# Clearing semaphores in runs, and five other edits at the seams of a 24-stage kernel

## The chip, the cores and the metric

The kernel runs on one core of one Trainium2 chip. The time is the device time of one execution in microseconds, median of three runs.

## The reference, cut to what matters

Two blocks of two layers each transform 256 rows of 1024 values. In the first block a layer is a mixer of four attentions, then a layer of 16,384 single-neuron experts; in the second it is a mixer (gated delta rule, or dilated attention) and a feed-forward net. Every sublayer is preceded by a norm modulated by rows computed from `c`, and its result is weighed by a gate row.

```python
def modulate(x, shift, scale):
    return layer_norm(x) * (1.0 + scale[:, None, :]) + shift[:, None, :]
...
    c_act = jax.nn.silu(c)
    for l in range(DEPTH):
        mod = c_act @ ada_w[l] + ada_b[l]
        sh_mix, sc_mix, g_mix, sh_ffn, sc_ffn, g_ffn = jnp.split(mod, 6, axis=-1)
        u = modulate(x, sh_mix, sc_mix)
        ...
        branches = (o_a, o_b, o_c, o_d)
        ...
        y = merged @ w_out[l]
        x = layer_norm(DN_ALPHA * x + g_mix[:, None, :] * y, ln1_g[l], ln1_b[l])
        u = modulate(x, sh_ffn, sc_ffn)
        y = peer_ffn(u, peer_wq[l], peer_keys[l], peer_u[l], peer_v[l])
        x = layer_norm(DN_ALPHA * x + g_ffn[:, None, :] * y, ln2_g[l], ln2_b[l])
    return x
...
        y = even_mixer(...) or odd_mixer(...)
        x = x + g_m * y
        hf = rms_norm_2(x, norm_ffn[i]) * (1.0 + sc_f) + sh_f
        x = x + g_f * conv_ffn(hf, ffn_w_up[i], ffn_conv_w[i], ffn_conv_b[i], ffn_w_down[i])
```

## The kernel before

All 256 rows stay in SBUF as two blocks of 128 (`x`), and the program is a chain of 24 stages. At the end of a stage GpSimd clears the stage's semaphores one by one, and a barrier of all engines follows. Matrix products run as three products of high and low parts (`Parts`): ScalarE writes the high part, VectorE the low one. Five kinds of stage end with a joined norm (`TurnedNorm`): statistics, normalised rows, transposes on TensorE, scale and shift of each half on ScalarE and VectorE, the split into parts, and some products on TensorE that nobody reads (`stay_awake`). The first stage computes the first modulation itself, half of it on VectorE from wide column blocks and half on TensorE as products with one column. In attention 16 steps are pipelined over the engines; VectorE copies the transposed probabilities of a step out of PSUM.

Of the kernel before, what the change touches and what calls it, by code (L numbers as in the profile page):

```python
# [15 lines left out]
P = 128  # L16
D = 1024
T = 256
# [238 lines left out]
class TurnedNorm:  # L257
# [3 lines left out]
    def __init__(self, s, g, x, row, gain_cols, uP, uT, u, banks):  # L261
# [16 lines left out]
        self.turned, self.uT_vector, self.uT_act, self.hi_done = (s.sem("norm_turned"), s.sem("norm_uT_vector"),  # L278
                                                                  s.sem("norm_uT_act"), s.sem("norm_hi_done"))
# [68 lines left out]
    def half_on_vector(self, dve, b):  # L348
        dve.wait_ge(self.turned, 2 * b + 1)
        for k in range(0, 4):  # L350
            ins = dve.tensor_scalar(self.uT[:, k, b * P:(b + 1) * P], self.ps[:, b, k], self.scale[:, k:k + 1], self.cols[:, k:k + 1],
                                    ALU.mult, ALU.add)
        ins.then_inc(self.uT_vector, 1)

    def half_on_act(self, act, b):
        act.wait_ge(self.turned, 2 * b + 2)
        act.wait_ge(self.cols_done, 1)
        for k in range(4, KD):
            ins = act.activation(self.uT[:, k, b * P:(b + 1) * P], self.ps[:, b, k], ACT.Identity, bias=self.cols[:, k:k + 1],
                                 scale=self.scale[:, k:k + 1])  # L360
        ins.then_inc(self.uT_act, 1)

    def high(self, act, b):
        for h, done in enumerate((self.uT_vector, self.uT_act)):
            act.wait_ge(done, b + 1)
            at = (slice(None), slice(h * 4, h * 4 + 4), slice(b * P, (b + 1) * P))
            self.uP.write_hi(act, at, self.uT[at]).then_inc(self.hi_done, 1)
# [8 lines left out]
def first_norm(nc, name, g, consts, c_all, x_in, ada_w, ada_b, x, uP, memory, ahead):  # L376
# [5 lines left out]
    WIDE, SLIM, HK = 512, 256, KD // 2  # L382
    SLIMS = D // SLIM
    with stage(nc, name) as s:
        c16 = s.sb("c16", [P, 2, KD])
        room = Room(memory[0])
        slim = [room.tile(KD, SLIM) for _ in range(SLIMS)]
        wide = [Room(memory[1]).tile(KD, WIDE), s.sb("wide", [P, KD, WIDE])[:]]
# [6 lines left out]
        ps_w = s.ps("ps_w", [P, 512])  # L395
        norm = TurnedNorm(s, g, x, None, None, uP, s.sb("uT", [P, KD, T]), u, ps[:])
        c_in, ident_in, iota_in, bias_in, x_in_done = s.sem("c_in"), s.sem("ident_in"), s.sem("iota_in"), s.sem("bias_in"), s.sem("x_in")
        slim_in = [s.sem(f"slim_in{j}") for j in range(SLIMS)]
        wide_in = [s.sem(f"wide_in{j}") for j in range(4)]
# [3 lines left out]
        with nc.Block() as block:  # L403
            @block.sync
            def _(sync):
                def load_wide(j):
                    v, h = divmod(j, 2)
                    at = slice(h * HK, (h + 1) * HK)
                    sync.dma_start(wide[v][:, at], w[:, at, v * WIDE:(v + 1) * WIDE]).then_inc(wide_in[j], 16)
# [12 lines left out]
            def _(pe):  # L422
                def slim_products(j):
                    pe.wait_ge(slim_in[j], 16)
                    for c in range(SLIM // P):
                        at = KD + j * (SLIM // P) + c
                        for k in range(KD):
                            mm = pe.matmul(ps_c[:, at:at + 1], slim[j][:, k, c * P:(c + 1) * P], g.silu[:, 0, k:k + 1],
                                           start=k == 0, stop=k == KD - 1)
                    return mm  # L430
# [13 lines left out]
                slim_products(0)  # L444
                slim_products(1)
                norm.turn(pe, 0, False)
                wide_sums(0)
                slim_products(2)
                norm.turn(pe, 1, False)
                slim_products(3)  # L450
                wide_sums(1).then_inc(sums_done, 1)
                stay_awake(pe, ps_w[:, 0:T], g.ident[:], x[:, 0, 0:T], 7)

            @block.scalar
            def _(act):
# [8 lines left out]
                norm.half_on_act(act, 0)  # L464
                norm.high(act, 0)
                norm.half_on_act(act, 1)
                norm.high(act, 1)

            @block.vector
            def _(dve):  # L470
                link = Chain(dve, link_v)

                def add_up(j):
                    v, h = divmod(j, 2)
                    dve.wait_ge(wide_in[j], 16)
# [27 lines left out]
                for b in range(TB):  # L503
                    norm.half_on_vector(dve, b)
# [253 lines left out]
def attend(nc, name, g, proj, qsw, mq, mkv, kcat, out, masks, nat_rows, sink_row, lams_rows, lam_init, subln_row, outP, then_load):  # L758
# [5 lines left out]
    NS, PER_KIND = len(STEPS), 4  # L764

# [39 lines left out]
    with stage(nc, name) as s:  # L805
# [34 lines left out]
        pT_done, pv_done, out_done = s.sem("pT_done"), s.sem("pv_done"), s.sem("out_done")  # L840
        dss_done, droot_done = s.sem("dss_done"), s.sem("droot_done")
# [8 lines left out]
        with nc.Block() as block:  # L850
# [28 lines left out]
            def _(pe):  # L879
# [30 lines left out]
                def turn_probs(i):  # L910
                    pe.wait_ge(exp_done, i + 1)
                    if i >= 1:
                        pe.wait_ge(pT_done, i)
                    for t in range(4):
# [5 lines left out]
                def weigh(i):  # L920
                    kind, h = STEPS[i]
                    dv = P if kind == "diff" else 64
                    pe.wait_ge(pT_done, i + 1)
                    if i >= 1:
                        pe.wait_ge(out_done, i)
# [43 lines left out]
            def _(act):  # L969
# [26 lines left out]

                def late_out(i):
# [6 lines left out]
                for i in range(NS + WEIGH):  # L1004
                    if i < NS:
                        turn_copy(i)
                    if EXPS <= i < NS + EXPS:
                        exps(i - EXPS)
                    if i == EXPS:
# [14 lines left out]
            def _(dve):  # L1024
# [41 lines left out]
                def probs_copy(i):  # L1066
# [3 lines left out]
                    dve.tensor_copy(pT[:, i % 2], ps_p[:]).then_inc(pT_done, 1)  # L1070
# [267 lines left out]
class Residual:  # L1338


    def __init__(self, s, x, y, gate_row, g_row, b_row, room=None):
# [9 lines left out]
    def load(self, sync):  # L1351
        sync.dma_start(self.gate[:], row_of(self.gate_row)).then_inc(self.gate_in, 16)
        sync.dma_start(self.g[:], row_of(self.rows[0])).then_inc(self.rows_in, 16)
# [6 lines left out]
    def weigh(self, dve, link, b, h):  # L1360
        at = slice(h * 512, (h + 1) * 512)
        r = self.r[:, b, at]
        dve.wait_ge(self.gate_in, 16)
# [8 lines left out]
    def centre(self, dve, link, b):  # L1372
        dve.wait_ge(self.rows_in, 32)
# [39 lines left out]
def turn_project_norm(nc, name, g, src, pre, x, gate_row, ln_rows, row, gain_cols, uP, uT, ahead, room=None, spare=None):  # L1413
# [5 lines left out]
    with stage(nc, name) as s:  # L1419
# [17 lines left out]
        with nc.Block() as block:  # L1437
# [8 lines left out]
            def _(pe):  # L1446
# [21 lines left out]
                stay_awake(pe, y[:, 0, 0:T], g.ident[:], x[:, 0, 0:T], 7)  # L1468

            @block.scalar  # L1470
            def _(act):
# [22 lines left out]
                norm.half_on_act(act, 0)  # L1494
                norm.root(act, 1)
                norm.high(act, 0)
                norm.half_on_act(act, 1)
                norm.high(act, 1)

            @block.vector  # L1500
            def _(dve):
# [48 lines left out]
def choose_and_gate(nc, name, g, uT, pre, keys, slotT, us, kept, table, room, then_load):  # L1550
# [19 lines left out]
    with stage(nc, name) as s:  # L1570
# [30 lines left out]
        e_done, e_kept = s.sem("e_done"), s.sem("e_kept")  # L1601
# [7 lines left out]
        with nc.Block() as block:  # L1609
# [79 lines left out]
            def _(act):  # L1689
# [40 lines left out]

                for n in range(PEER_G):
# [25 lines left out]
            def _(dve):  # L1757
# [22 lines left out]

                for n in range(PEER_G):
# [53 lines left out]
def experts(nc, name, uP, table, kept, sources, pre_v, y, silu, ada, mods, spread):  # L1835
# [10 lines left out]
    with stage(nc, name) as s:  # L1846
# [22 lines left out]
        v_hi, v_split, v_used = s.sem("v_hi"), s.sem("v_split"), s.sem("v_used")  # L1869
        gelu_done, gated, w_hi, w_split = s.sem("gelu_done"), s.sem("gated"), s.sem("w_hi"), s.sem("w_split")  # L1870
# [22 lines left out]
        with nc.Block() as block:  # L1893
            @block.sync
            def _(sync):
# [14 lines left out]
                rounds(sync, loads)  # L1910

# [148 lines left out]
def residual_norm_turn(nc, name, g, x, y, gate_row, ln_rows, row, gain_cols, uP, uT, ahead):  # L2060

    with stage(nc, name) as s:
        if uT is None:
            uT = s.sb("uT", [P, KD, T])
        res = Residual(s, x, y, gate_row, *ln_rows)
# [3 lines left out]
        with nc.Block() as block:  # L2069
# [8 lines left out]
            def _(pe):  # L2078
# [3 lines left out]
                stay_awake(pe, y[:, 0, 0:T], g.ident[:], x[:, 0, 0:T], 7)  # L2082

            @block.scalar
            def _(act):
# [5 lines left out]
                norm.half_on_act(act, 0)  # L2091
                norm.high(act, 0)
                norm.half_on_act(act, 1)
# [3 lines left out]
            def _(dve):  # L2097
# [13 lines left out]
                norm.half_on_vector(dve, 0)  # L2111
# [830 lines left out]
def conv_ffn(nc, name, g, hP, pre, pre_d, taps_d, bias_d, x, gate_row, following=None):  # L2942
# [8 lines left out]
    with stage(nc, name) as s:  # L2951
# [48 lines left out]
        with nc.Block() as block:  # L3000
# [24 lines left out]
            def _(pe):  # L3025
# [22 lines left out]
                if norm:  # L3048
# [3 lines left out]
                    stay_awake(pe, y[:, 0, 0:T], g.ident[:], x[:, 0, 0:T], 7)  # L3052

            @block.scalar
            def _(act):
# [28 lines left out]
                if norm:  # L3084
# [3 lines left out]
                    norm.half_on_act(act, 0)  # L3088
                    norm.high(act, 0)
                    norm.half_on_act(act, 1)  # L3090
# [3 lines left out]
            def _(dve):  # L3094
# [52 lines left out]
                if norm:  # L3147
                    norm.half_on_vector(dve, 0)
                    norm.second_rows(dve, link)
                    norm.low(dve, 0)  # L3150
                    norm.half_on_vector(dve, 1)
# [17 lines left out]
def first_mixer(nc, g, a, l, x, uP, mod, start, following):  # L3169
    with ExitStack() as stack:  # L3170
        merged = stack.enter_context(nc.sbuf_tensor(f"merged{l}", [P, TB, D], F32))
        with ExitStack() as middle:
# [6 lines left out]
            with ExitStack() as inner:  # L3179
# [8 lines left out]
                with ExitStack() as first:  # L3188
# [14 lines left out]
                              (a["ln1_g"][l], a["ln1_b"][l]), *following(), Room(turns[:]), outP)  # L3203


def expert_layer(nc, g, a, l, x, uP, spread, mod, start, summing):
    with ExitStack() as stack:
# [6 lines left out]
        def following():  # L3214
            uT = choice.enter_context(nc.sbuf_tensor(f"choice_uT{l}", [P, KD, T], F32, side="right"))
            query0 = choice.enter_context(nc.sbuf_tensor(f"query0_{l}", [P, KD, P], F32, side="right"))
            wq = Ahead(nc, choice, f"wq{l}", [[P, KD, P]], 4, query_weights, [[query0]])
            chosen_from.extend((uT, wq))
            return a["mods"][l][FFN_COLS:FFN_COLS + 2 * D], None, uP, uT, [lambda sync: wq.load(sync, 0, 0, query_weights)]
        first_mixer(nc, g, a, l, x, uP, mod, start, following)  # L3220
        uT, wq = chosen_from
        slotT = stack.enter_context(nc.sbuf_tensor(f"slotT{l}", [P, 3, T], F32))
        with ExitStack() as inner:
            kept = inner.enter_context(nc.sbuf_tensor(f"kept{l}", [P, EARLY, T], F32))
# [9 lines left out]
            choose_and_gate(nc, f"choose{l}", g, uT, wq, keys, slotT, us, kept, table, room, vs.first)  # L3234
            choice.close()
            y = summing.enter_context(nc.psum_tensor(f"expert_y{l}", [P, TB, D], F32))
            experts(nc, f"experts{l}", uP, table, kept, up_weights, vs, y, g.silu, (a["ada_w_all"], a["ada_b_all"]), a["mods"], spread)
    return y
# [46 lines left out]
def two_blocks(nc, a, out):  # L3285
# [3 lines left out]
    with ExitStack() as stack:  # L3289
# [8 lines left out]
        y = None  # L3298
        for l in range(DEPTH):
# [9 lines left out]
            def end_experts(done, row, gain_cols, uT, ahead):  # L3309
                residual_norm_turn(nc, f"ffn_out{done}", g, x, y, a["mods"][done][FFN_GATE:FFN_GATE + D],  # L3310
# [3 lines left out]
            y = expert_layer(nc, g, a, l, x, uP, spreads[l], mod, start, summing)  # L3314
# [146 lines left out]
```

## Time and profile before

| | before |
|---|---|
| median of 3 runs (lowest to highest) | 3705.65 us (3697.76 to 3712.69) |
| profiled execution | 3707.12 us, span 3705.4 us |
| granted TensorE clock, mean of the span | 0.965 |
| TensorE products busy | 3416.9 us (92%) |
| VectorE busy | 2606.5 us (70%) |
| ScalarE busy | 1772.1 us (48%) |
| GpSimd busy | 225.4 us (6%) |
| DMA | 637.36 MB, mean 172 GB/s |

The busy shares are averages over 24 stages that are limited by different engines. Semaphore and register instructions are not counted as busy. Time in which no engine works therefore shows only as idle time of all of them: between the last instruction of one stage and the first of the next.

### The profile page before, as it was taken

To read this page: it belongs to the slowest core of one execution; us is meant where nothing else is said; L and a number is where in the kernel's file an instruction comes from. 1 tells how busy PE (TensorE), PEld (TensorE's weight loads), DVE (VectorE), ACT (ScalarE), POOL (GpSimd) and SP (SyncE) were. 2 spreads that over 40 slices of the span, in tenths; PEclk is the share of its full clock that TensorE was granted. 3 is DMA by queue.
4 is the path that set the end of the run, shared out by engine and by line. 5 is a ranking of instruction groups with operands and counts; after the bars stand their busy time and mean duration, and the time that the engine had idled before them with its cause. 6 is when DMAs were issued, how large, how long until landed. Compare 5 with 4: busy or idle time off the path is not lost. (4 is left out here: it accounts for less than half of the span.)

```text
span 3705.4 us, 60894 instructions
## 1 busy us (share of the span) xinstructions
PE 3416.9 (92%) x19966; PEld 3013.4 (81%) x19966; DVE 2606.5 (70%) x5145; ACT 1772.1 (48%) x3303; POOL 225.4 (6%) x106
## 2 busy tenths in 40 slices
PE   8989899899999978889799999999978799898898
PEld 7877777789998978878687899898967698787797
DVE  4478769778887876576689777787756566445665
ACT  2354327755555544444239555555533354444353
POOL 0011000001011100100000001110102000001000
PEclk9999999999999999999999999999989899899999
DMA  6327432377777765246231677777751244452252
GB/s 232 109 59 285 159 126 80 103 235 251 256 246 240 250 222 160 69 152 235 93 118 35 208 256 240 243 249 253 235 171 64 92 175 166 141 188 87 101 191 107
DMA packets 258417, 637.36 MB, mean 172 GB/s; under 512 B 39144, under 2 KB 70376, under 8 KB 252096
## 3 DMA queue, kind: packets, MB, share of 16 engines
q1 hardware_dynamic: 219700, 560.42, 45.6%
q10 hardware_dynamic: 38540, 74.68, 5.9%
q8 instruction: 99, 1.62, 0.2%
q14 instruction: 78, 0.64, 0.1%
HBM read 633.88 MB, written 1.14 MB: 171 GB/s over the span
## 5 line engine op out<-in xcount | busy, mean ns | idle before, releaser
L154 PE MATMUL experts_ps_h<-uP_hi,experts_u_hi 128*128 128x256 f32 x1728 | 489.5, 283 | 4.0 <-DVE experts_u_lo L142 3.8
L156 PE MATMUL experts_ps_h<-uP_hi,experts_u_lo 128*128 128x256 f32 x1728 | 489.1, 283 | 0.0
L155 PE MATMUL experts_ps_h<-uP_lo,experts_u_hi 128*128 128x256 f32 x1728 | 489.0, 283 | 0.0
L142 DVE TENSOR_TENSOR experts_u_lo<-kept,experts_u_hi 128x512 fp32r<-128x512 f32 x432 | 353.9, 835 | 150.4 <-ACT experts_u_hi L139 138.2
L139 ACT ACTIVATE experts_u_hi<-kept 128x512 fp32r<-128x512 f32 x432 | 268.6, 630 | 346.7 <-PE experts_ps_h L156 275.9
L142 DVE TENSOR_TENSOR experts_v_lo<-u_w,experts_v_hi 128x512 fp32r<-128x512 f32 x432 | 298.4, 691 | 86.3 <-ACT experts_v_hi L139 79.6
L154 PEld LDWEIGHTS experts_ps_h<-uP_hi,experts_u_hi 128*128 128x128 f32 x1728 | 330.7, 191 | 18.3 <-DVE experts_u_lo L142 10.2
L154 PE MATMUL expert_y<-experts_v_hi,experts_w_hi 128*128 128x512 f32 x864 | 339.2, 393 | 1.1 <-DVE experts_w_lo L142 1.1
L155 PE MATMUL expert_y<-experts_v_lo,experts_w_hi 128*128 128x512 f32 x864 | 338.8, 392 | 0.0
L155 PEld LDWEIGHTS experts_ps_h<-uP_lo,experts_u_hi 128*128 128x128 f32 x1728 | 330.8, 191 | 7.7
L139 ACT ACTIVATE experts_v_hi<-u_w 128x512 fp32r<-128x512 f32 x432 | 271.6, 629 | 135.9 <-PE expert_y L156 135.2
L156 PE MATMUL expert_y<-experts_v_hi,experts_w_lo 128*128 128x512 f32 x864 | 336.1, 389 | 0.0
L156 PEld LDWEIGHTS experts_ps_h<-uP_hi,experts_u_lo 128*128 128x128 f32 x1728 | 330.8, 191 | 0.0
L240 POOL PARTITION_ALL_REDUCE kept<-kept x35 | 122.2, 3492 | 1831.9 <-DVE kept L234 1831.9
L234 DVE SCALAR_TENSOR_TENSOR kept<-kept,silu 128x512 f32<-128x512 f32 x280 | 209.8, 749 | 11.0 <-DMA kept<-in_ada_w_all 5.8
L154 PE MATMUL ffn_ps_u<-uP_hi,ffn_up_hi 128*128 128x256 f32 x704 | 201.0, 286 | 5.0 <-DVE ffn_up_lo L142 4.9
L155 PE MATMUL ffn_ps_u<-uP_lo,ffn_up_hi 128*128 128x256 f32 x704 | 200.4, 285 | 0.0
L156 PE MATMUL ffn_ps_u<-uP_hi,ffn_up_lo 128*128 128x256 f32 x704 | 200.4, 285 | 0.0
L156 PEld LDWEIGHTS expert_y<-experts_v_hi,experts_w_lo 128*128 128x128 f32 x864 | 162.3, 188 | 35.3
L154 PEld LDWEIGHTS expert_y<-experts_v_hi,experts_w_hi 128*128 128x128 f32 x864 | 163.1, 189 | 30.2 <-DVE experts_w_lo L142 2.0
L155 PEld LDWEIGHTS expert_y<-experts_v_lo,experts_w_hi 128*128 128x128 f32 x864 | 163.1, 189 | 25.7
L1831 DVE TENSOR_SCALAR choose_col<-iota,slotT 128x128 f32<-128x128 f32 x512 | 163.9, 342 | 6.5 <-PE choose_ps_q L1669 5.9
(630 smaller groups left out, 8154.0 us busy)
## 6 DMA issues: line engine op xcount, KB each, us to landing
u_w<-in_peer_v SPq DMA_DIRECT2D x256, 512.0 KB, 4.4
kept<-in_peer_u SPq DMA_DIRECT2D x216, 512.0 KB
kept<-in_ada_w_all ACTq DMA_DIRECT2D x140, 512.0 KB, 5.3
up_w<-in_ffn_w_up SPq DMA_DIRECT2D x44, 1024.0 KB, 5.6
up_w<-in_od_w_in SPq DMA_DIRECT2D x36, 1024.0 KB, 5.2
in_w<-in_w_in SPq DMA_DIRECT2D x48, 752.0 KB, 4.4
turns<-in_w_gate SPq DMA_DIRECT2D x32, 1024.0 KB, 6.0
down_w<-in_ffn_w_down SPq DMA_DIRECT2D x44, 512.0 KB, 3.4
```

The costliest lines, as they stand in the source:

```text
L139: return act.activation(self.hi[at], value, ACT.Copy)
L142: return dve.tensor_tensor(self.lo[at], value, self.hi[at].bitcast(F32), ALU.subtract)
L154: pe.matmul(out, left.hi[left_at], right.hi[right_at], start=start, stop=False, skip_group_check=skip)
L155: pe.matmul(out, left.hi[left_at], right.lo[right_at], start=False, stop=False, skip_group_check=skip)
L156: return pe.matmul(out, left.lo[left_at], right.hi[right_at], start=False, stop=stop, skip_group_check=skip)
L234: dve.scalar_tensor_tensor(out=self.acc[:], in0=self.w[:, q % 2, v], scalar=self.silu[:, m // 2, k:k + 1], in1=self.acc[:] if k else self. ...
L240: pool.partition_all_reduce(self.total, self.acc[:], P, REDUCE.add).then_inc(self.summed, 1)
L1831: ins = dve.tensor_scalar(col[:, n % 2, v], g.iota[:], slotT[:, 1, at], slotT[:, 2, at], ALU.is_equal, ALU.mult)
```

## The change

Six edits are made together. (1) A stage's semaphores are cleared by one instruction for each run of neighbouring numbers. (2) In the first stage the columns 1024 to 2047 of the modulation are loaded as two blocks of 512 columns, like the first 1024; TensorE multiplies `silu` as the stationary column with 512 moving columns, ScalarE copies the resulting row, and four small products turn it into columns. (3) In the joined norms `stay_awake` has 2 calls instead of 7 (none in the first stage), and the second half of block 1 goes to VectorE before the low parts; after a mixer ScalarE takes both halves of block 0. (4) Ahead of the choice of experts the norm no longer writes the parts; the choice stage writes them before its first own work on ScalarE and VectorE. (5) The gate row and the gain row of the norm after the experts are loaded at the end of the experts stage, into the buffer `kept`, which lives on. (6) In attention VectorE copies one half of the transposed probabilities and ScalarE the other.

```diff
+def runs_of(sems):
+    numbers = sorted({sem.num for sem in sems})
+    firsts = [n for n in numbers if n - 1 not in numbers]
+    lasts = [n for n in numbers if n + 1 not in numbers]
+    return [range(first, last + 1) for first, last in zip(firsts, lasts)]
...
-        for sem in s.sems:
-            nc.gpsimd.sem_clear(sem)
+        for run in runs_of(s.sems):
+            nc.gpsimd.sem_clear(run)
         nc.all_engine_barrier()
...
-                for j in range(SLIMS):
-                    load_wide(j)
-                    sync.dma_start(slim[j], w[:, :, D + j * SLIM:D + (j + 1) * SLIM]).then_inc(slim_in[j], 16)
+                for j in range(2):
+                    for h in range(2):
+                        load_wide(ON_VECTOR[j], h)
+                        load_wide(ON_TENSOR[j], h)
...
-                def slim_products(j):
-                    pe.wait_ge(slim_in[j], 16)
-                    for c in range(SLIM // P):
-                        at = KD + j * (SLIM // P) + c
-                        for k in range(KD):
-                            mm = pe.matmul(ps_c[:, at:at + 1], slim[j][:, k, c * P:(c + 1) * P], g.silu[:, 0, k:k + 1],
-                                           start=k == 0, stop=k == KD - 1)
+                def row_products(j, h):
+                    v = ON_TENSOR[j]
+                    pe.wait_ge(wide_in[v][h], 16)
+                    for k in range(h * HK, (h + 1) * HK):
+                        mm = pe.matmul(ps_r[0:1, j], g.silu[:, 0, k:k + 1], wide[v][:, k], start=k == 0, stop=k == KD - 1)
+                    if h:
+                        mm.then_inc(row_summed, 1)
+
+                def turn_row(j):
+                    pe.wait_ge(row_done, j + 1)
+                    for c in range(WIDE // P):
+                        at = ON_TENSOR[j] * (WIDE // P) + c
+                        mm = pe.matmul(ps_c[:, at:at + 1], row[:, j, c * P:(c + 1) * P], ones[0:1, :], start=True, stop=True)
                     return mm
...
-                slim_products(0)
-                slim_products(1)
+                row_products(0, 0)
+                row_products(0, 1)
                 norm.turn(pe, 0, False)
                 wide_sums(0)
-                slim_products(2)
+                turn_row(0)
+                row_products(1, 0)
                 norm.turn(pe, 1, False)
-                slim_products(3)
-                wide_sums(1).then_inc(sums_done, 1)
-                stay_awake(pe, ps_w[:, 0:T], g.ident[:], x[:, 0, 0:T], 7)
+                wide_sums(1)
+                row_products(1, 1)
+                turn_row(1).then_inc(sums_done, 1)
...
# attention
+                def probs_copy(i):
+                    act.wait_ge(pt_done, i + 1)
+                    if i >= 2:
+                        act.wait_ge(pv_done, i - 1)
+                    act.activation(pT[:, i % 2, HALF:], ps_p[:, HALF:], ACT.Copy).then_inc(pT_act_done, 1)
...
-                    dve.tensor_copy(pT[:, i % 2], ps_p[:]).then_inc(pT_done, 1)
+                    dve.tensor_copy(pT[:, i % 2, 0:HALF], ps_p[:, 0:HALF]).then_inc(pT_done, 1)
...
# norm after a mixer
-                stay_awake(pe, y[:, 0, 0:T], g.ident[:], x[:, 0, 0:T], 7)
+                stay_awake(pe, y[:, 0, 0:T], g.ident[:], x[:, 0, 0:T], 2)
...
-                norm.half_on_act(act, 0)
+                for h in range(2):
+                    norm.half_on_act(act, 0, h)
                 norm.root(act, 1)
-                norm.high(act, 0)
-                norm.half_on_act(act, 1)
-                norm.high(act, 1)
+                if parts_too:
+                    norm.high(act, 0)
+                norm.half_on_act(act, 1, 1)
+                if parts_too:
+                    norm.high(act, 1)
...
                 norm.stats(dve, link, 1)
-                norm.half_on_vector(dve, 0)
                 norm.second_rows(dve, link)
-                norm.low(dve, 0)
-                norm.half_on_vector(dve, 1)
-                norm.low(dve, 1)
+                norm.half_on_vector(dve, 1, 0)
+                if parts_too:
+                    norm.low(dve, 0)
+                    norm.low(dve, 1)
...
# choice of experts, ahead of its first work
+                for at in u_halves:
+                    uP.write_hi(act, at, uT[at]).then_inc(uP_hi, 1)
...
+                for h, at in enumerate(u_halves):
+                    dve.wait_ge(uP_hi, h + 1)
+                    uP.write_lo(dve, at, uT[at])
...
# experts, end of the queue's work
                 rounds(sync, loads)
+                rows = Room(kept[:, 0:IN_RING].rearrange("p n t -> p (n t)"))
+                sync.wait_ge(u_split, 2 * (TILES - 1))
+                sync.wait_ge(work.stored, 16 * (GATE_UNITS + 1))
+                sync.dma_start(rows.tile(D), row_of(gate_row)).then_inc(rows_in, 16)
+                sync.wait_ge(u_split, 2 * TILES)
+                sync.dma_start(rows.tile(D), row_of(gain_row)).then_inc(rows_in, 16)
+                sync.wait_ge(rows_in, 32)
...
# norm after the experts (and, but for the first line, after the feed-forward net)
-        res = Residual(s, x, y, gate_row, *ln_rows)
+        res = Residual(s, x, y, gate_row, *ln_rows, Room(kept[:].rearrange("p n t -> p (n t)")), held=True)
...
-                stay_awake(pe, y[:, 0, 0:T], g.ident[:], x[:, 0, 0:T], 7)
+                stay_awake(pe, y[:, 0, 0:T], g.ident[:], x[:, 0, 0:T], 2)
...
                 norm.second_rows(dve, link)
+                norm.half_on_vector(dve, 1, 0)
                 norm.low(dve, 0)
-                norm.half_on_vector(dve, 1)
                 norm.low(dve, 1)
```

## Rows read from the trace of the kernel before

**Rows 1.** Clears (all, then 50 to 60 us) and copies: ns min/median/max, first and last start.

```profile
L77 POOLq EVENT_SEMAPHORE_RANGE_CLEAR  x567: 44/44/48, 54.0 to 3705.0; - x189
...
L77 POOLq EVENT_SEMAPHORE_RANGE_CLEAR  x32: 44/44/48, 54.0 to 56.2; - x32
...
L1070 DVE COPY attend_pT<-attend_ps_p x32: 1209/1224/1226, 192.2 to 1620.9; 128x1024 f32<-128x1024 f32 x32
```

**Rows 2.** Timeline, first stage: start us, us, instruction, [idle before, releaser].

```profile
26.64 3.11 DVE L481 SCALAR_TENSOR_TENSOR mix_norm_acc<-mix_norm_wide,silu,mix_norm_acc 128x512 f32<-128x512 f32 x4 [1.30 <-DMA mix_norm_wide<-in_ada_w_all]
...
47.27 0.17 DVE L499 COPY mix_norm_norm_cols<-mix_norm_ps_c 128x16 f32<-128x16 f32 x1 [17.52 <-PE mix_norm_ps_c L436]
```

**Rows 3.** Timeline, norm after the experts (first row) and after the mixer.

```profile
1377.04 0.69 DVE L1364 TENSOR_TENSOR ffn_out_rows<-expert_y,ffn_out_rows 128x512 f32<-128x512 f32 x1 [8.44 <-DMA ffn_out_rows<-modulations]
...
466.69 1.36 DVE L351 TENSOR_SCALAR choice_uT<-mix_out_ps_t,mix_out_norm_scale,mix_out_norm_cols 128x128 f32<-128x128 f32 x4
...
470.58 4.88 PE L254 MATMUL mix_out_y<-x,ident 128*128 128x256 f32 x14
```

More of the change, by code:

```diff
@@ L277, in __init__ @@
         self.u_done = [s.sem(f"norm_u_done{b}") for b in range(TB)]
-        self.turned, self.uT_vector, self.uT_act, self.hi_done = (s.sem("norm_turned"), s.sem("norm_uT_vector"),
-                                                                  s.sem("norm_uT_act"), s.sem("norm_hi_done"))
+        self.turned, self.hi_done = s.sem("norm_turned"), s.sem("norm_hi_done")
+        self.half_done = [[s.sem(f"norm_half_done{b}{h}") for h in range(2)] for b in range(TB)]
     def load(self, sync):
@@ L346, in second_rows, with half_on_vector, half_on_act @@
             ins.then_inc(self.u_done[1], 1)
-    def half_on_vector(self, dve, b):
-        dve.wait_ge(self.turned, 2 * b + 1)
-        for k in range(0, 4):
+    def half_on_vector(self, dve, b, h):
+        dve.wait_ge(self.turned, 2 * b + h + 1)
+        for k in range(4 * h, 4 * h + 4):
             ins = dve.tensor_scalar(self.uT[:, k, b * P:(b + 1) * P], self.ps[:, b, k], self.scale[:, k:k + 1], self.cols[:, k:k + 1],
                                     ALU.mult, ALU.add)
-        ins.then_inc(self.uT_vector, 1)
-    def half_on_act(self, act, b):
-        act.wait_ge(self.turned, 2 * b + 2)
+        ins.then_inc(self.half_done[b][h], 1)
+    def half_on_act(self, act, b, h):
+        act.wait_ge(self.turned, 2 * b + h + 1)
         act.wait_ge(self.cols_done, 1)
-        for k in range(4, KD):
+        for k in range(4 * h, 4 * h + 4):
             ins = act.activation(self.uT[:, k, b * P:(b + 1) * P], self.ps[:, b, k], ACT.Identity, bias=self.cols[:, k:k + 1],
                                  scale=self.scale[:, k:k + 1])
-        ins.then_inc(self.uT_act, 1)
+        ins.then_inc(self.half_done[b][h], 1)
     def high(self, act, b):
-        for h, done in enumerate((self.uT_vector, self.uT_act)):
-            act.wait_ge(done, b + 1)
+        for h in range(2):
+            act.wait_ge(self.half_done[b][h], 1)
             at = (slice(None), slice(h * 4, h * 4 + 4), slice(b * P, (b + 1) * P))
@@ L386, in first_norm @@
         room = Room(memory[0])
-        slim = [room.tile(KD, SLIM) for _ in range(SLIMS)]
-        wide = [Room(memory[1]).tile(KD, WIDE), s.sb("wide", [P, KD, WIDE])[:]]
+        wide = [Room(memory[1]).tile(KD, WIDE), s.sb("wide", [P, KD, WIDE])[:], room.tile(KD, WIDE), room.tile(KD, WIDE)]
+        row = s.sb("row", [1, 2, WIDE])
         acc = s.sb("acc", [P, 2, WIDE])
@@ L394, in first_norm @@
         ps_c = s.ps("ps_c", [P, 512])
-        ps_w = s.ps("ps_w", [P, 512])
+        ps_r = s.ps("ps_r", [P, 2, WIDE])
         norm = TurnedNorm(s, g, x, None, None, uP, s.sb("uT", [P, KD, T]), u, ps[:])
         c_in, ident_in, iota_in, bias_in, x_in_done = s.sem("c_in"), s.sem("ident_in"), s.sem("iota_in"), s.sem("bias_in"), s.sem("x_in")
-        slim_in = [s.sem(f"slim_in{j}") for j in range(SLIMS)]
-        wide_in = [s.sem(f"wide_in{j}") for j in range(4)]
+        wide_in = [[s.sem(f"wide_in{v}{h}") for h in range(2)] for v in range(UNITS)]
+        row_summed, row_done = s.sem("row_summed"), s.sem("row_done")
         silu_done, ones_done, acc_done, link_v = s.sem("silu_done"), s.sem("ones_done"), s.sem("acc_done"), s.sem("link_v")
@@ L463, in _ @@
                 norm.root(act, 1)
-                norm.half_on_act(act, 0)
-                norm.high(act, 0)
-                norm.half_on_act(act, 1)
-                norm.high(act, 1)
+                for j in range(2):
+                    act.wait_ge(row_summed, j + 1)
+                    act.activation(row[:, j], ps_r[0:1, j], ACT.Copy).then_inc(row_done, 1)
+                for b in range(TB):
+                    norm.half_on_act(act, b, 1)
+                for b in range(TB):
+                    norm.high(act, b)
             @block.vector
@@ L503, in _ @@
                 for b in range(TB):
-                    norm.half_on_vector(dve, b)
+                    norm.half_on_vector(dve, b, 0)
                 for b in range(TB):
@@ L1008, in _ @@
                         exps(i - EXPS)
+                    if PROBS <= i < NS + PROBS:
+                        probs_copy(i - PROBS)
                     if i == EXPS:
@@ L1338, with __init__ @@
 class Residual:
-    def __init__(self, s, x, y, gate_row, g_row, b_row, room=None):
+    def __init__(self, s, x, y, gate_row, g_row, b_row, room=None, held=False):
+        self.held = held
         self.x, self.y, self.rows = x, y, (g_row, b_row)
@@ L1351, in load @@
     def load(self, sync):
-        sync.dma_start(self.gate[:], row_of(self.gate_row)).then_inc(self.gate_in, 16)
-        sync.dma_start(self.g[:], row_of(self.rows[0])).then_inc(self.rows_in, 16)
+        if not self.held:
+            sync.dma_start(self.gate[:], row_of(self.gate_row)).then_inc(self.gate_in, 16)
+            sync.dma_start(self.g[:], row_of(self.rows[0])).then_inc(self.rows_in, 16)
         sync.dma_start(self.b[:], row_of(self.rows[1])).then_inc(self.rows_in, 16)
@@ L1362, in weigh @@
         r = self.r[:, b, at]
-        dve.wait_ge(self.gate_in, 16)
+        if not self.held:
+            dve.wait_ge(self.gate_in, 16)
         link(dve.tensor_tensor(r, self.y[:, b, at], self.gate[:, at], ALU.mult))
@@ L1410, in as_pieces, with turn_project_norm @@
     return memory.rearrange("p k t -> p (k t)").rearrange("p (k n) -> p k n", k=Pieces.K)
-def turn_project_norm(nc, name, g, src, pre, x, gate_row, ln_rows, row, gain_cols, uP, uT, ahead, room=None, spare=None):
+def turn_project_norm(nc, name, g, src, pre, x, gate_row, ln_rows, row, gain_cols, uP, uT, ahead, room=None, spare=None, parts_too=True):
     NW, NQ = 512, 4
@@ L1493, in _ @@
                     res.root(act, 1)
-                norm.half_on_act(act, 0)
+                for h in range(2):
+                    norm.half_on_act(act, 0, h)
                 norm.root(act, 1)
-                norm.high(act, 0)
-                norm.half_on_act(act, 1)
-                norm.high(act, 1)
+                if parts_too:
[3 more added lines that the diff above has]
+                    norm.high(act, 1)
             @block.vector
@@ L1600, in choose_and_gate @@
         ps_g = ps_q
-        e_done, e_kept = s.sem("e_done"), s.sem("e_kept")
+        e_done, e_kept, uP_hi = s.sem("e_done"), s.sem("e_kept"), s.sem("uP_hi")
+        u_halves = [(slice(None), slice(4 * h, 4 * h + 4)) for h in range(2)]
         q_done, qT_done, s_done, sc_done, best_done = (s.sem("q_done"), s.sem("qT_done"), s.sem("s_done"),
@@ L1832, in _, with experts @@
                     ins.then_inc(hot_done, 1)
-def experts(nc, name, uP, table, kept, sources, pre_v, y, silu, ada, mods, spread):
+def experts(nc, name, uP, table, kept, sources, pre_v, y, silu, ada, mods, spread, gate_row, gain_row):
     RING = 2
@@ L2057, in _, with residual_norm_turn @@
                 rounds(dve, step)
-def residual_norm_turn(nc, name, g, x, y, gate_row, ln_rows, row, gain_cols, uP, uT, ahead):
+def residual_norm_turn(nc, name, g, x, y, kept, gate_row, ln_rows, row, gain_cols, uP, uT, ahead):
     with stage(nc, name) as s:
@@ L2090, in _ @@
                 norm.root(act, 1)
-                norm.half_on_act(act, 0)
+                norm.half_on_act(act, 0, 1)
                 norm.high(act, 0)
-                norm.half_on_act(act, 1)
+                norm.half_on_act(act, 1, 1)
                 norm.high(act, 1)
@@ L2110, in _ @@
                 norm.stats(dve, link, 1)
-                norm.half_on_vector(dve, 0)
+                norm.half_on_vector(dve, 0, 0)
                 norm.second_rows(dve, link)
+                norm.half_on_vector(dve, 1, 0)
                 norm.low(dve, 0)
-                norm.half_on_vector(dve, 1)
                 norm.low(dve, 1)
@@ L3087, in _ @@
                     norm.root(act, 1)
-                    norm.half_on_act(act, 0)
+                    norm.half_on_act(act, 0, 1)
                     norm.high(act, 0)
-                    norm.half_on_act(act, 1)
+                    norm.half_on_act(act, 1, 1)
                     norm.high(act, 1)
@@ L3147, in _ @@
                 if norm:
-                    norm.half_on_vector(dve, 0)
+                    norm.half_on_vector(dve, 0, 0)
                     norm.second_rows(dve, link)
+                    norm.half_on_vector(dve, 1, 0)
                     norm.low(dve, 0)
-                    norm.half_on_vector(dve, 1)
                     norm.low(dve, 1)
@@ L3202, in first_mixer @@
             turn_project_norm(nc, f"mix_out{l}", g, merged, out_w, x, a["mods"][l][MIX_GATE:MIX_GATE + D],
-                              (a["ln1_g"][l], a["ln1_b"][l]), *following(), Room(turns[:]), outP)
+                              (a["ln1_g"][l], a["ln1_b"][l]), *following(), Room(turns[:]), outP, False)
 def expert_layer(nc, g, a, l, x, uP, spread, mod, start, summing):
@@ L3214, in following @@
         def following():
+            kept = summing.enter_context(nc.sbuf_tensor(f"kept{l}", [P, EARLY, T], F32, side="right"))
             uT = choice.enter_context(nc.sbuf_tensor(f"choice_uT{l}", [P, KD, T], F32, side="right"))
@@ L3233, in expert_layer @@
             keys = Ahead(nc, choice, f"keys{l}", [[P, PEER_G, NKEYS]], 1, lambda n: [a["peer_keys"][l]], [[room.tile(PEER_G, NKEYS)]])
-            choose_and_gate(nc, f"choose{l}", g, uT, wq, keys, slotT, us, kept, table, room, vs.first)
+            choose_and_gate(nc, f"choose{l}", g, uT, uP, wq, keys, slotT, us, kept, table, room, vs.first)
             choice.close()
             y = summing.enter_context(nc.psum_tensor(f"expert_y{l}", [P, TB, D], F32))
-            experts(nc, f"experts{l}", uP, table, kept, up_weights, vs, y, g.silu, (a["ada_w_all"], a["ada_b_all"]), a["mods"], spread)
-    return y
+            experts(nc, f"experts{l}", uP, table, kept, up_weights, vs, y, g.silu, (a["ada_w_all"], a["ada_b_all"]), a["mods"], spread,
+                    a["mods"][l][FFN_GATE:FFN_GATE + D], a["ln2_g"][l])
+    return y, kept
 def even_mixer(nc, g, a, x, uP, start, gate_row, following):
@@ L3313, in two_blocks @@
             mod = (units, g.silu[:, of // 2], a["ada_w_all"][of], a["ada_b_all"][of], a["mods"][of], 2 * D)
-            y = expert_layer(nc, g, a, l, x, uP, spreads[l], mod, start, summing)
+            ended = expert_layer(nc, g, a, l, x, uP, spreads[l], mod, start, summing)
         rows = [a["mods"][DEPTH + i] for i in range(2)]
```

31 lines of the change are left out of this document (18 added, 13 removed).

## The prediction

> The program is a chain of 24 stages, each closed by a barrier, and at those seams no engine has work. GpSimd clears one semaphore at a time there: 567 clears in all, and the 32 of the first stage start between 54.0 and 56.2 us, so one costs 0.071 us, with every engine waiting [rows 1]. That is 40 us. If the numbers of a stage form two or three runs and a run costs what one semaphore costs now, some 4 us stay: 36 us gained, all of it on the path.
>
> The first norm waits for TensorE's column products: the last wide half is there at 26.64, but VectorE reads the sums only at 47.27, after 17.52 us of idling [rows 2]. With row products the loads decide. The last megabyte should land near 30 us; four products of 512 columns take up to 6 us, going by 0.73 us for a call of 256 columns at the mixed clock of this stage; copy, turns and sums take two. The sums come near 38 us: 9 us gained.
>
> In the norm after the experts VectorE idles 8.44 us until the gate row has landed, about 4 us of that after the stage has begun [rows 3]; with the row there already both stages save 8 us together. In the norm after the mixer the calls that keep TensorE awake last until 475.46, and VectorE's half of block 0 (1.36 us) stands ahead of the second rows [rows 3]; both go, and so does the split: 4 us in each, 8 us in all. The other joined ends give 4 us.
>
> In attention VectorE is nearly always busy and hands over half of 1.22 us, 32 times [rows 1]. ScalarE has room, but TensorE is close behind; I take half of the 19 us, 9 us.
>
> Sum: 36 + 9 + 8 + 8 + 4 + 9 = 74 us, so 3632 us. The strongest way to the other side: a clear of a run costs as much as its single clears, and ScalarE's copies delay the exponentials by 0.6 us in each of 32 steps; then 29 us are gained and 19 lost, and the time is 3696 us, no change that counts. I predict 3634 us, between 3614 and 3660, with chances of 0.95 for faster, 0.04 for the same and 0.01 for slower.

## The result, and the profile after

| | before | after |
|---|---|---|
| median of 4 runs (lowest to highest) | 3703.78 us (3697.76 to 3712.69) | 3639.56 us (3637.32 to 3645.77) |
| ratio, 95% interval | | 0.9827 (0.9803 to 0.9851) |
| profiled execution | 3707.12 us, span 3705.4 us | 3638.55 us, span 3636.8 us |
| granted TensorE clock, mean of the span | 0.965 | 0.966 |
| TensorE products busy | 3416.9 us | 3378.2 us (93%) |
| VectorE busy | 2606.5 us | 2584.5 us (71%) |
| ScalarE busy | 1772.1 us | 1796.5 us (49%) |

The kernel is 64.2 us faster by the medians, 1.7%, and 5.6 us above the 3634 us that were predicted. Between the two profiled executions, which lie 68.6 us apart, TensorE's products got 38.7 us shorter; the other 29.9 us are time in which TensorE waited before and waits no longer.

The line that clears semaphores, in the trace after, first in all and then at the end of the first stage (ns min/median/max, first and last start):

```profile
L85 POOLq EVENT_SEMAPHORE_RANGE_CLEAR  x80: 44/52/228, 42.4 to 3636.4; - x80
...
L85 POOLq EVENT_SEMAPHORE_RANGE_CLEAR  x1: 228/228/228, 42.4 to 42.4; - x1
```

567 clears have become 80 [rows 1]. The first stage, which spent 2.2 us on 32 clears, ends with one of 0.228 us. In neither trace does any engine work during a clear. From the last instruction of any engine in a stage to the first in the next, the 22 stage ends with work behind them took 52.9 us together before and 20.9 us after.

The end of the first stage, the norm after the experts, and the norm after the mixer with the stage behind it, from the timeline after (start us, us, instruction, [idle before, releaser]):

```profile
30.08 3.60 PE L435 MATMUL mix_norm_ps_r<-proj,silu 128*1 128x512 f32 x8
33.71 0.59 ACT L481 ACTIVATE mix_norm_row<-mix_norm_ps_r 1x512 f32<-1x512 f32 x1 [11.24 <-PE mix_norm_ps_r L435]
35.51 0.17 DVE L517 COPY mix_norm_norm_cols<-mix_norm_ps_c 128x16 f32<-128x16 f32 x1 [6.86 <-PE mix_norm_ps_c L443]
...
449.45 1.92 PE L262 MATMUL mix_out_y<-x,ident 128*128 128x256 f32 x4
452.18 6.16 PE L1670 MATMUL choose_ps_q<-choice_uT,query 128*128 128x256 f32 x16 [0.81 <-PEq L86]
...
1342.76 0.69 DVE L1397 TENSOR_TENSOR kept<-expert_y,kept 128x512 f32<-128x512 f32 x1 [3.00 <-PEq L86]
```

VectorE reads the sums of the first modulation at 35.51 instead of 47.27 [rows 2]. In the norm after the experts its idle time is 3.00 us instead of 8.44, and ends with the barrier instead of a load [rows 3]. TensorE's last calls after the mixer end at 451.37, so that the barrier is through at 452.0, but then the first 16 products of the choice of experts take 6.16 us. In the timeline before they took 3.69 us:

```profile
478.27 3.69 PE L1633 MATMUL choose_ps_q<-choice_uT,query 128*128 128x256 f32 x16 [2.81 <-PEq L78]
```

To see where the time went I split both traces at the barriers. A stage's body is the time from GpSimd's last semaphore instruction of one barrier to its first clear at the next stage end; clears go from there to the end of the last clear. Stages of one kind are added up, microseconds. The last three columns belong to experiments told below.

```
                                     before    after   runs alone  single clears  7 calls
first norm                             54.0     42.4      54.3         42.9         42.3
input products (2)                    239.9    240.4     240.7        240.5        239.6
attention (2)                         205.3    203.7     216.0        203.3        204.8
merge (2)                             279.0    278.7     278.2        279.0        278.5
norm after a mixer (2)                 94.8     88.5      95.4         86.6         93.1
choice of experts (2)                 434.1    439.1     433.6        439.0        436.3
experts (2)                          1347.4   1342.3    1347.8       1341.8       1344.7
norm after the experts (2)             63.0     53.5      62.8         53.5         57.0
first stage of the delta rule          78.5     80.2      78.5         81.1         78.5
eight other stages                    863.0    855.2     860.4        858.2        855.2
all bodies                           3658.9   3623.7    3667.5       3625.9       3629.9
all clears                             41.3      7.6       8.0         42.7          7.6
number of clears                        567       80        90          591           80
```

Of the 68.6 us between the two profiled executions, 33.7 are clears, 11.6 the first norm and 9.5 the norms after the experts. The norms after the mixers gave 6.3, and the choice of experts took back 5.0. Attention gave 1.6, which is no more than its stages differ between traces of the same code: they took 203.7, 203.3 and 204.8 us in the three kernels of the table that have the new attention.

### The profile page after: what moved, and what is told of

Read it like the earlier page. It is cut to its first block and busy times, and to the rows that moved or that the text cites. A ratio compares the mean times of both kernels' runs of the same rounds, so it can differ in the third digit from the quotient of the medians.

```text
span 3636.8 us, 60139 instructions
## 1 busy us (share of the span) xinstructions
PE 3378.2 (93%) x19802; PEld 2966.9 (82%) x19802; DVE 2584.5 (71%) x5125; ACT 1796.5 (49%) x3349; POOL 224.7 (6%) x106
```

## Experiment 1: runs alone

The kernel before with the clearing in runs and nothing else (`runs_of` as in the change).

```diff
-        for sem in s.sems:
-            nc.gpsimd.sem_clear(sem)
+        for run in runs_of(s.sems):
+            nc.gpsimd.sem_clear(run)
```

> The kernel before with nothing changed but the clearing of semaphores in runs. The traces give 41.3 us for the clears of the kernel before (567 of them, summed over 24 stage ends) and 7.6 us for the 80 clears of the changed kernel. Theory A (every engine waits for the clears, so their time comes off whole): 32 to 36 us gained, time near 3670 us, ratio 0.990 to 0.992, and the stages' bodies unchanged within 2 us in sum. Theory B (the next stage then waits longer for its first loads or starts TensorE at the lower clock, so a good part is given back): 15 to 25 us gained, time 3679 to 3689 us, with the bodies of several stages longer.

Measured: 3672.39 us median of 4 runs, against 3700.01 us for the kernel before on the same chip; ratio 0.9926 (0.9910 to 0.9943), 27.6 us gained. The clears in its trace:

```profile
L85 POOLq EVENT_SEMAPHORE_RANGE_CLEAR  x90: 44/47/207, 54.3 to 3680.2; - x90
```

They take 8.0 us instead of 41.3, as theory A has it, and all bodies but those of attention together are 2.2 us shorter than before: taken together, the stages do not pay for their earlier start, as theory B had it. The profiled execution was the slowest of the four (3682.36 us; the others 3671.28 to 3673.35), and its attention stages were 10.7 us longer than in the trace before. Their windows, the two stages before and then of this kernel (columns: window, length, busy time of TensorE products, weight loads, VectorE, ScalarE, GpSimd, each with its number of instructions, granted clock, DMA share, GB/s; the last two windows begin 0.9 and 0.6 us ahead of the stage):

```profile
179.00:283.50 104.50, 85.80 (x624) 75.17 (x624) 71.71 (x193) 51.28 (x161) 16.16 (x16) 0.92 0.20 58
...
1527.70:1628.40 100.70, 84.02 (x624) 73.44 (x624) 71.52 (x193) 51.28 (x161) 15.93 (x16) 0.93 0.21 60
```

```profile
175.40:284.90 109.50, 89.33 (x624) 76.86 (x624) 71.66 (x193) 51.50 (x162) 15.96 (x16) 0.86 0.19 56
1514.90:1622.90 108.00, 90.96 (x624) 79.21 (x624) 71.33 (x193) 51.27 (x161) 15.92 (x16) 0.86 0.20 56
```

VectorE's and ScalarE's busy times are the same; TensorE's granted clock is 0.86 instead of 0.92 and 0.93. The median lies near A's time, but the gain of 27.6 us lies between A's 32 to 36 us and B's 15 to 25, and the interval, 3667 to 3679 us on 3700.01, reaches up to the edge of B's. The trace speaks for A; in that execution a part of the gain was lost in attention, along with TensorE's clock.

## Experiment 2: single clears

The kernel after with its semaphores cleared one by one.

```diff
-        for run in runs_of(s.sems):
-            nc.gpsimd.sem_clear(run)
+        for sem in s.sems:
+            nc.gpsimd.sem_clear(sem)
```

> The changed kernel with its semaphores cleared one by one again; the other five edits stay. Theory A: the clears cost about 40 us again and 33 us of the gain are lost, time near 3672 us, ratio to the kernel before near 0.991; the five other edits together are then worth about 31 us, in the first stage (11.6) and the norms after the experts (9.5) above all. Theory B (the shorter stage ends carry most of the gain, clears little): the time stays under 3655 us.

Measured: 3675.53 us median of 4 runs, ratio to the kernel before 0.9941 (0.9925 to 0.9958). It is 36.0 us slower than the median of the kernel after (measured at another time, when the kernel before took 3703.78 us), and its clears cost 42.7 us instead of 7.6:

```profile
L85 POOLq EVENT_SEMAPHORE_RANGE_CLEAR  x591: 44/44/48, 42.9 to 3673.3; - x197
```

Its bodies, 3625.9 us together, are within 2.2 us of those after. So theory B falls: without the runs more than half of the gain is gone. The other five edits by themselves gave 24.5 us by these medians (16 to 28 by the interval), less than the 31 expected. In the traces their worth is larger: all bodies together are 33.0 us shorter than before.

## Experiment 3: seven calls again

The kernel after with 7 calls to keep TensorE awake, in the norms after the mixers and projections, after the experts and after the feed-forward net.

```diff
# the same line at three places
-                stay_awake(pe, y[:, 0, 0:T], g.ident[:], x[:, 0, 0:T], 2)
+                stay_awake(pe, y[:, 0, 0:T], g.ident[:], x[:, 0, 0:T], 7)
```

> The changed kernel with 7 calls instead of 2 to keep TensorE awake, in all three joined norms that have them. Theory C (with 2 calls TensorE enters the next stage at the lower clock): the first 16 products of the choice stages take about 3.7 us instead of 6.2, those stages lose 2.4 us each and the first stage of the delta rule 1.7 us; the norms after the mixers get 3 to 4 us longer each, and the sum of the stages touched changes by less than 4 us. Theory D (the writing of the parts at the start of the choice stage is what delays it): the choice stages stay at 219.5 us up to their clears.

Measured, one execution: 3644.7 us, span 3642.9 us. That is 5.1 us above the median of the kernel after and inside its range (up to 3645.77), so only the trace can say what the calls are worth. The first products of the choice of experts and of the delta rule, windows before (columns as above):

```profile
478.20:481.80 3.60, 3.53 (x16) 2.96 (x16) 0.00 (x0) 0.00 (x0) 0.00 (x0) 1.00 0.73 246
...
2746.90:2750.50 3.60, 3.50 (x16) 1.37 (x16) 0.26 (x3) 0.00 (x0) 0.00 (x0) 1.00 0.02 5
```

The same two stretches after, with 2 calls:

```profile
452.10:458.20 6.10, 6.02 (x17) 4.94 (x18) 2.36 (x2) 2.00 (x2) 0.00 (x0) 0.58 0.82 305
...
2696.10:2701.40 5.30, 5.22 (x16) 1.76 (x16) 0.26 (x3) 0.00 (x0) 0.00 (x0) 0.68 0.01 3
```

And with 7 calls again:

```profile
454.50:458.40 3.90, 3.69 (x16) 2.96 (x16) 2.36 (x2) 2.04 (x3) 0.00 (x0) 1.00 0.70 243
2703.90:2707.50 3.60, 3.49 (x16) 1.37 (x16) 0.26 (x3) 0.00 (x0) 0.00 (x0) 1.00 0.00 0
```

The granted clock is 0.58 and 0.68 with 2 calls and 1.00 with 7, and the products have their old length again: theory C holds for the first choice stage and for the delta rule, whose first stage is back at 78.5 us. The choice stages get only 1.4 and 1.3 us shorter, though, not 2.4, and in the second the first products had run at the higher clock with 2 calls too, so that its 1.3 us cannot come from them. Another wait stands there. In the timeline of this kernel, in the first choice stage:

```profile
459.57 2.21 PE L1670 MATMUL choose_ps_q<-choice_uT,gate_table 128*128 128x256 f32 x9 [1.25 <-DMA gate_table<-in_peer_wq]
```

In the second choice stage after, with 2 calls:

```profile
1776.55 3.69 PE L1670 MATMUL choose_ps_q<-choice_uT,query 128*128 128x256 f32 x16 [1.46 <-PEq L86]
...
1781.59 2.64 PE L1670 MATMUL choose_ps_q<-choice_uT,gate_table 128*128 128x256 f32 x11 [1.35 <-DMA gate_table<-in_peer_wq]
```

And before, in the first:

```profile
481.83 3.72 PE L1633 MATMUL choose_ps_q<-choice_uT,gate_table 128*128 128x256 f32 x16
```

The second block of query weights, whose load is issued when the stage starts, lands 1.25 and 1.35 us after TensorE is done with the first; before, TensorE went on at once. In the second choice stage this wait is there with 2 calls too, where the first products ran at the higher clock; in the first one the slow products covered it. The parts are written in just these microseconds (ScalarE 2.00 us, VectorE 2.36 us), so theory D isn't excluded for this half of the loss, though not as it was put: the stages did not stay at 219.5 us. With the clearing in runs alone the block of the first choice stage landed 3.6 us after its issue, as before; after the whole change it took 4.9 us. So neither the clearing nor the number of calls delays it, but something in the other edits, which move the parts into this stage and also lay buffers out otherwise (`kept` is taken earlier). Which of the two it is was not tried and is open.

The norms after the mixers became 4.7 us longer together (3 to 4 us each were expected), those after the experts 3.5 us, and the choice of experts and the first stage of the delta rule 2.8 and 1.7 us shorter: 3.7 us in sum is what the fewer calls are worth by these stages. It is an estimate: the second choice stage's 1.3 us of it are not shown to be theirs, and without them it is 5.0 us.

## Experiment 4: one engine copies

The kernel after with VectorE alone copying the probabilities; ScalarE's copy goes, and with it TensorE's waits for it.

```diff
...
-                    act.activation(pT[:, i % 2, HALF:], ps_p[:, HALF:], ACT.Copy).then_inc(pT_act_done, 1)
...
-                    dve.tensor_copy(pT[:, i % 2, 0:HALF], ps_p[:, 0:HALF]).then_inc(pT_done, 1)
+                    dve.tensor_copy(pT[:, i % 2], ps_p[:]).then_inc(pT_done, 1)
```

> The changed kernel with VectorE alone copying the probabilities in attention again. Theory E (a step of attention lasts as long as TensorE's chain, 5.26 us in both traces, and the copy is beside it): the two attention stages, 103.4 and 100.2 us up to their clears, get longer by no more than 2 us each. Theory F (VectorE bounds the step, as the prediction had it): they get longer by about 5 us each, 9 to 10 us together.

Measured, one execution: 3636.98 us, span 3635.2 us. The windows of its two attention stages, and then of those after:

```profile
164.50:268.80 104.30, 88.38 (x624) 76.65 (x624) 71.62 (x193) 51.39 (x161) 16.19 (x16) 0.89 0.20 58
1492.50:1593.20 100.70, 82.61 (x624) 72.86 (x624) 72.15 (x193) 51.28 (x161) 15.98 (x16) 0.95 0.21 60
```

```profile
163.70:267.00 103.30, 85.59 (x624) 74.91 (x624) 63.66 (x193) 59.58 (x177) 15.89 (x16) 0.92 0.21 59
...
1490.90:1591.10 100.20, 82.56 (x624) 71.86 (x624) 63.55 (x193) 59.39 (x177) 15.81 (x16) 0.93 0.21 61
```

VectorE has 8 us more to do in each stage and ScalarE 8 us less, and the bodies are 0.8 and 0.3 us longer. The granted clocks differ (0.89 instead of 0.92, then 0.95 instead of 0.93), once to this kernel's loss and once to its favour, so the sum of 1.1 us is the safer reading, and it is no more than two traces of the same attention code differ by. Theory F, with 9 to 10 us, falls.

The steps themselves, before and then after (VectorE, timeline):

```profile
201.25 1.23 DVE L1063 TENSOR_REDUCE attend_mx<-attend_ps_s 128x4 f32<-128x1024 f32 x1 [0.89 <-PE attend_ps_s L907]
204.42 0.69 DVE L1077 TENSOR_TENSOR attend_dtmp<-attend_ps_o,attend_rtot 128x512 f32<-128x512 f32 x1 [0.52 <-PE attend_ps_o L928]
206.51 1.23 DVE L1063 TENSOR_REDUCE attend_mx<-attend_ps_s 128x4 f32<-128x1024 f32 x1 [0.88 <-PE attend_ps_s L907]
```

```profile
182.54 0.69 DVE L1107 TENSOR_TENSOR attend_dtmp<-attend_ps_o,attend_rtot 128x512 f32<-128x512 f32 x1 [1.24 <-PE attend_ps_o L950]
184.64 1.23 DVE L1093 TENSOR_REDUCE attend_mx<-attend_ps_s 128x4 f32<-128x1024 f32 x1 [0.88 <-PE attend_ps_s L927]
189.90 1.22 DVE L1093 TENSOR_REDUCE attend_mx<-attend_ps_s 128x4 f32<-128x1024 f32 x1 [0.89 <-PE attend_ps_s L927]
```

From one maximum to the next it is 5.26 us in both. VectorE's shorter copy turned into a longer wait for TensorE.

## Why the prediction was right, and which of its terms were not

The main cause of the gain is that semaphores are cleared in runs. It removes about 34 of the 41 us in which every engine waited for GpSimd at 24 stage ends: the traces have 41.3 us of clears before and 7.6 us after, and no other engine works during one. With the clearing put back one by one, and all else left, the kernel was 36.0 us slower by the medians (3675.53 us against 3639.56) and its clears cost 42.7 us. With the clearing in runs alone, the kernel before gained 27.6 us, with an interval of 21 to 33 us (ratio 0.9926).

- Clears, 36 us predicted. The price was read from the trace: 32 clears of the first stage started between 54.0 and 56.2 us, 0.071 us apiece, 567 in all. It proved right because no engine worked in that time. The stage ends after hold one to seven runs, 80 in all; a clear takes 44 to 228 ns. They cost 7.6 us, where the prediction allowed 4, so 33.7 us were gained.
- The first norm, 9 us predicted, 11.6 us measured. The products with one column were rightly taken for what held the end. Their successors were to wait for the loads, and that step does not hold: the last load landed at 28.3 us (15.7 us after its issue at 12.59), while TensorE worked on end from 21.95 to 33.68 us and came to the four last row products at 30.08, so from there on its own chain set the end. Those four were put at up to 6 us, by the price of a call at a mixed clock; they took 3.60 us. VectorE read the sums at 35.51 instead of 47.27 us.
- Rows loaded ahead for the norms after the experts, 8 us predicted for the two. Those stages got 9.5 us shorter, but not by the rows alone: with seven calls to keep TensorE awake put back they were 3.5 us longer, so some 6 us are left for the rows and the new order of VectorE's work. VectorE starts with the barrier, at 1342.76, where it had waited some 4 us into the stage for the gate row.
- The norms after the mixers, 8 us predicted for the two. Here the step failed that took a stage's end for the whole matter. The ends came 4.0 and 2.4 us sooner, but the choice of experts behind them got 2.4 and 2.6 us longer, so that 1.3 us were left. In the first of the two, TensorE entered the choice of experts with a granted clock of 0.58 over its first 6.1 us, a mixture of the 1.2 and the 2.4 GHz level; its first 16 products took 6.16 us instead of 3.69. Ahead of that it had run 8 transposes and 2 calls to stay awake, after an idle stretch of 7.56 us; before the change it had run 7 calls. With 7 calls again the clock was 1.00 and the products took 3.69 us. The Trainium skill, "TensorE: Matmul & The Clock Gate", Part 1, has these two levels, with the lower one for an engine that has been idle, and says that how many products run at it differs from run to run. The traces agree: in the second choice stage the same 16 products took 3.69 us with 2 calls too, and 6.36 us with 2 calls and the clearing one by one. In that second stage after the change TensorE waited 1.35 us for the second block of query weights, which before the change it never did, and some 1.0 us more was lost in the middle of the stage. This last 1.0 us is no effect of the change that shows: with VectorE alone copying in attention, and this stage as it is after the change, the stage took 217.9 us instead of 219.4. With 7 calls the same wait for the block, 1.25 us, showed in the first choice stage, so that only 1.4 us of its 2.4 came back. Why that block lands later than before is open; with the clearing in runs alone it did not, and the parts, which the change moved into this stage, are written in the same microseconds.
- The same loss stood in a place that the prediction did not look at: the first products of the delta rule took 5.30 instead of 3.61 us at a clock of 0.68, and that stage got 1.7 us longer. Cutting the calls was still worth it, by an estimate of 3.7 to 5.0 us from the lengths of these norms and of the stages behind them.
- Attention, 9 us predicted for giving half of VectorE's copy to ScalarE, 1.6 us measured, which is no more than the two stages differ between traces of the same attention code (203.3 to 204.8 us). The step that failed is that VectorE, "nearly always busy", bounds a step there. It is busy for 72 of 104 us, but the step lasts 5.26 us from one maximum to the next both before and after: it follows TensorE's chain of turns, scores and weighing. VectorE's idle time before it takes up the weighed values rose from 0.90 and 0.52 us in two steps before to 1.24 and 1.05 us in two steps after, ended by TensorE each time; and in the kernel with the clearing in runs alone, where TensorE's granted clock in the first attention stage was 0.86 instead of 0.92, with VectorE as busy as before, the stage took 108.6 instead of 104.5 us. With VectorE copying alone again the two stages were 0.8 and 0.3 us longer.
- The other joined ends, 4 us predicted: the two after the projections gave 1.7 us and the one after the first feed-forward net 2.5 us, 4.2 us together. The 3.5 us at the end of the norms after the experts, counted above, come on top.

The measured terms add up to 33.7 + 11.6 + 9.5 + 1.3 + 4.2 + 1.6 = 61.9 us, and 1.7 us go off for the delta rule: 60.2 us. The two profiled executions lie 68.6 us apart. Most of the remaining 8.4 us stands in stages for which the prediction has no term: the experts were 5.1 us shorter and the last feed-forward net 3.0 us. The experts took 1341.8 to 1344.7 us in every trace with the other five edits and 1347.4 and 1347.8 us in the two without, so that a part of this belongs to the edits, by a way that no run shows. In the net the granted clock was 0.97 before and 0.98 after, and with only the clearing changed it was also shorter, by 3.7 us; the medians, 64.2 us apart, lie closer to the sum. So the prediction of 3634 us came near because one large term, the clears, was read off directly and came out within 2.3 us. The rest is in part luck: two terms were too high (attention by 7.4 us, the mixers' norms by 6.7 us), and what stood against them were terms that were too low by 4.3 us and the 8 us in stages without a term.

One thing stays open. The clearing alone gained 27.6 us and the other five edits alone 24.5 us, 52.1 us together, where the whole change gained 64.2. The intervals are wide enough for the sum to close, 37 to 61 us against 55 to 73 us. Part of the gap is the kernel before itself: beside the kernel after it took 3703.78 us, beside these two 3700.01, and taken against 3703.78 they would have gained 31.4 and 28.3 us. In the traces the parts nearly close: 33.3 us less of clears with the clearing alone and 33.0 us less of bodies with the other five edits, against 68.6 us. In the trace with the clearing alone the two attention stages were 10.7 us longer than before, at a granted clock of 0.86 instead of 0.92 and 0.93, but its three other executions were 9 to 11 us faster than that one, so this is not what keeps the medians apart.

## What to carry to other kernels

Time at a stage end in which all engines wait is on the path for its full length: find in the trace the queue instructions between the last work and the next, multiply by the number of stages, and price it before anything else. When calls that keep TensorE awake are cut, count the first products of the next stage too, with their granted clock. An engine that is busy for 70% of a stage need not bound it; compare the step from one round to the next with its own chain and with those of the other engines.

## What the runs showed of the hardware that was not expected

One clear of a run costs far less than its single clears, though more than one of them: the end of the first stage took 0.228 us with one run and 2.53 us when its 36 semaphores were cleared one by one, with the other edits left as they were. The numbers of a stage's semaphores lie in more pieces further into the program: one or two runs in each of the first five stages, seven in the first feed-forward net, where the clears still take 0.58 us. The granted clock of TensorE in the same stage, doing the same work, differs between executions by enough to see: up to its clears, the first attention stage took 104.5 us at 0.92 in the kernel before and 108.6 us at 0.86 with only the clearing changed.

A shorter stage end also changes the clock at which the next stage starts. These are TensorE's first products behind the first feed-forward net, the same work, in the kernel before, with the clearing in runs alone, and after (timeline: start us, us, instruction, [idle before, releaser]):

```profile
3168.58 4.61 PE L254 MATMUL qkv_proj_ps<-uP_hi 128*128 128x256 f32 x20 [3.67 <-PEq L78]
...
3149.70 2.62 PE L262 MATMUL qkv_proj_ps<-uP_hi 128*128 128x256 f32 x20 [1.29 <-PEq L86]
...
3107.57 4.61 PE L262 MATMUL qkv_proj_ps<-uP_hi 128*128 128x256 f32 x20 [2.98 <-PEq L86]
```

With 7 calls and single clears TensorE had idled for 3.67 us and started at a granted clock of 0.50, the lower level; with 7 calls and clears in runs it had idled for 1.29 us and started at 1.00, the higher one. After the change, with 2 calls, it had idled for 2.98 us and started at 0.50 again; with 7 calls put back, and nothing else, it started at 1.00. So by these traces the two edits act on each other: the shorter stage end lets the calls do what they are for, and cutting the calls gives that back here.
